# Second and fourth weight sums of the up projection on GpSimd instead of VectorE

## What was changed

The sums 2 and 4 of pair `NPLAIN + 2` and later go to GpSimd's queue, between the tail copies of one step and the head copies of the next; those of the first two pairs stay on VectorE. The waits are the same semaphores as before. 17 pairs are affected.

```diff
@@ GpSimd @@
+        def sum_2(n):
+
+            e, r = pair_set(n), sum_set(n)
+            pool.wait_ge(sum_in[r], 2 * sum_count(n))
+            pool.wait_ge(vh_in[e], set_count(n))
+            pool.wait_ge(product, PRODUCT_NO[n - 2, 3])
+            nc.gpsimd.tensor_tensor(s24_raw[e][:, 0:512].rearrange("p (c w) -> p c w", c=2), s13_raw[r][:, 0:2, :],
+                                    v_high[e][:].rearrange("p (c w) -> p c w", c=2), ALU.add).then_inc(s24_made, 1)
+
+        def sum_4(n):
+
+            e = pair_set(n)
+            pool.wait_ge(s24_made, 2 * pair_no(n) - 1)
+            pool.wait_ge(g_in[e], set_count(n))
+            nc.gpsimd.tensor_tensor(s24_raw[e][:, 512:SLOT], s24_raw[e][:, 0:512], g_raw[e][:, 512:SLOT], ALU.add).then_inc(s24_made, 1)
+
         for n in range(3):
             conv_heads(n)
         add_to_v_low(NPLAIN)
         for n in range(FT):
             if n in (NPLAIN - 1, NPLAIN):
                 add_to_v_low(n + 2)
+            if NPLAIN < n < FT - 1:
+                sum_2(n + 1)
+                sum_4(n + 1)
             if n >= 1 and n + 2 < FT:
                 conv_heads(n + 2)
@@ VectorE @@
             if n > NPLAIN:
                 value_lo(n)
+            if n == NPLAIN:
+                sum_2(n + 1)
             if n + 1 < FT:
-                sum_2(n + 1)
                 sums_13_lo(n + 1)
             value_second(n)
-            if n + 1 < FT:
+            if n == NPLAIN:
                 sum_4(n + 1)
             f_product(n - 1)
```

## The computation

```python
def conv_ffn(h, conv_state, w_ffn_up, conv_w, conv_b, w_ffn_down):
    u = h @ w_ffn_up                      # D_MODEL 1024 -> 2 * D_FF = 5632
    T = u.shape[1]
    ext = jnp.concatenate([conv_state.astype(u.dtype), u], axis=1)
    c = conv_b + sum(conv_w[i] * ext[:, i:i + T] for i in range(CONV_W))
    g, val = c[..., :D_FF], c[..., D_FF:]
    f = (jax.nn.gelu(g, approximate=True) * val) @ w_ffn_down
    return f, ext[:, -(CONV_W - 1):]
```

## Where the time went without the edit

| | |
|---|---|
| median of three runs | 979.38 us |
| the profiled execution's own time, its span | 979.86 us, 978.1 us |
| TensorE busy | 955.3 us, 98% of the span |
| VectorE busy | 613.3 us, 63% |
| ScalarE busy | 433.0 us, 44% |
| GpSimd busy | 286.6 us, 29% |

### Its profile

The page is one execution under the profiler, slowest core; times in us unless marked ns, Lnnn a source line. Parts: engine busy times, 40 slices in busy tenths (PEclk is TensorE's granted clock), DMA queues, the critical chain, the costliest instruction groups (busy, mean ns, idle before and its releaser), DMA issues.

```text
span 978.1 us, 19388 instructions
## 1 busy us (share of the span) xinstructions
PE 955.3 (98%) x7546; PEld 845.0 (86%) x7546; DVE 613.3 (63%) x1052; ACT 433.0 (44%) x872; POOL 286.6 (29%) x412
## 2 busy tenths in 40 slices
PE   6999999999999999999999999999999999999997
PEld 4888787788999999999888778999999999777775
DVE  5455125445366886877117589899999999633235
ACT  6333323432444433333223475666666667433313
POOL 1102003143171334345301005355655561000200
PEclk9999999999999999999999999999999999999999
DMA  7534445455687767668925347588888883453853
GB/s 276 196 136 157 170 171 180 165 193 172 237 298 244 233 228 219 214 216 268 332 90 177 113 151 269 139 227 219 205 223 222 227 215 86 173 172 140 301 182 121
DMA packets 55655, 194.65 MB, mean 199 GB/s; under 512 B 8312, under 2 KB 14904, under 8 KB 54032
## 3 DMA queue, kind: packets, MB, share of 16 engines
q1 hardware_dynamic: 32336, 130.17, 39.0%
q0 software_dynamic: 23040, 63.07, 23.0%
q10 hardware_dynamic: 192, 0.20, 0.1%
HBM read 181.18 MB, written 56.27 MB: 243 GB/s over the span
## 4 chain that ended last, share of the span: by engine, by line
PE 76%; DVE 9%; DMA 8%; issue 3%; ACT 3%; POOL 1%; DVEq 0%; ACTq 0%; SPq 0%; POOLq 0%
PE bank L1698 11%; PE bank L1700 11%; PE bank L1699 11%; PE bank L2270 5%; PE bank L2272 5%; PE bank L2271 5%; PE bank L1785 4%; PE bank L1791 4%; PE bank L1790 4%; DMA qbc<-sample_queries 3%; PE bank L1717 3%; PE bank L1680 2%; DMA g_raw<-in_weights 1%; DVE prod L2600 1%; PE bank L2120 1%
## 5 line engine op out<-in xcount | busy, mean ns | idle before, releaser
L2399 DVE TENSOR_TENSOR wlo<-wraw,whi 128x1024 fp32r<-128x1024 f32 x94 | 114.8, 1222 | 257.3 <-ACT whi L1058 257.3
L1058 ACT ACTIVATE whi<-wraw 128x1024 fp32r<-128x1024 f32 x94 | 99.6, 1059 | 291.2 <-PE bank L1700 183.1
L1698 PE MATMUL bank<-whi,T1h 128*128 128x512 f32 (+1 forms) x288 | 113.4, 394 | 0.1
L1785 PE MATMUL bank<-T1h,whi 128*128 128x272 f32 x384 | 113.4, 295 | 0.0
L1791 PE MATMUL bank<-T1h,wlo 128*128 128x272 f32 x384 | 111.0, 289 | 0.0
L1790 PE MATMUL bank<-T1l,whi 128*128 128x272 f32 x384 | 110.4, 287 | 0.0
L1700 PE MATMUL bank<-whi,T1l 128*128 128x512 f32 (+1 forms) x288 | 109.9, 382 | 0.0
L1699 PE MATMUL bank<-wlo,T1h 128*128 128x512 f32 (+1 forms) x288 | 109.9, 381 | 0.0
L1785 PEld LDWEIGHTS bank<-T1h,whi 128*128 128x128 f32 x384 | 72.3, 188 | 4.8 <-issue 4.5
L1790 PEld LDWEIGHTS bank<-T1l,whi 128*128 128x128 f32 x384 | 72.4, 188 | 0.0
L1791 PEld LDWEIGHTS bank<-T1h,wlo 128*128 128x128 f32 x384 | 72.2, 188 | 0.0
(11 more groups left out here) (378 smaller groups left out, 2662.1 us busy)
## 6 DMA issues: line engine op xcount, KB each, us to landing
wraw<-in_weights SPq DMA_DIRECT2D x102, 512.0 KB, 4.6
out_s_kv_g<-in_cache_kv_g SPq DMA_DIRECT2D x64, 511.0 KB
qbc<-sample_queries POOLq DMA_DIRECT2D x48, 256.0 KB, 5.0
s_raw<-in_weights SPq DMA_DIRECT2D x38, 256.0 KB, 3.9
g_raw<-in_weights SPq DMA_DIRECT2D x19, 512.0 KB, 6.5
s_raw<-in_weights POOLq DMA_DIRECT2D x38, 256.0 KB, 7.1
kvk<-in_cache_kv_g POOLq DMA_DIRECT2D x32, 256.0 KB, 4.2
kvv<-in_cache_kv_g POOLq DMA_DIRECT2D x16, 512.0 KB, 8.0
```

The costliest lines, as they stand in the source:

```text
L1058: nc.scalar.activation(w_halves(s)[0], w_source(s), ACT.Copy).then_inc(w_hi, 1)
L1698: one = mm(P[i][:, 0:w], xh, Wh, start=st, stop=False)
L1785: one = mm(dst, Wh, Th[:, k, c], start=k == 0, stop=False)
L2399: v.tensor_tensor(lo, w_source(s), hi.bitcast(F), ALU.subtract).then_inc(w_lo, 1)
```

## A guess before measuring

TensorE was taken to bound the stage. Worst case 2.11 less 1.37 and 0.2, 0.54 us a pair, 9 us over 17 pairs; a third, 3 us, on 979.4 gave 982.4 us, range 979.0 to 989.0.

## On the chip

The kernel now needs 0.98% more time.

The kernel after takes 989.31 us, the median of four runs (988.61 to 989.64), against 979.5 us (979.01 to 980.17) for the kernel before in the same comparison: a ratio of 1.0098, 95% interval 1.0086 to 1.0110. The change costs 9.8 us. The profiled execution took 988.61 us, with a span of 986.7 us, against 978.1 us before.

The account below looks back on a forecast made before the run.

Parts of the forecast that it names:

- the lateness that the forecast also named: Low halves of the first and third sums wait for the second sum, which GpSimd makes late; no separate size given.
- TensorE sets the pace, so there is next to nothing to win.: Stage of summed pairs: TensorE works 29.92 us of 30, VectorE 28.40, so a faster VectorE fills no TensorE idle time.
- What VectorE has left is 0.2 us a pair: VectorE's wait ahead of the gate's first half, ended by TensorE's product: 2.2 us over 11 pairs.
- The two engines exclude one another in both directions.: While both read SBUF, VectorE and GpSimd block each other; two GpSimd sums hold VectorE up to 2.11 us a pair.
- GpSimd would be shut out between back-to-back instructions: VectorE's back-to-back instructions keep GpSimd out, making the second sum late for the first and third sums' low halves; no size.
- Some of the up to 2.11 us a pair: Part of the two GpSimd sums' hold-up falls on VectorE's PSUM reads or idle time; likeliest loss 3 us.
- the worst case of 9 us: Over 17 pairs: hold-up 2.11 us less 1.37 saved and 0.2 idle, 0.54 us a pair.
- The discount: Taking a third of the 9 us worst case as likeliest, 3 us, for hold-up falling on PSUM reads or idle time.
- The bound of 2.11: Most that two GpSimd sums, 1.06 us for each 128x512, hold VectorE up in a pair: 2.11 us.

## Review

### Why the direction was right and the size was not

The forecast was a slower kernel, 982.4 us in a range of 979.0 to 989.0; measured were 989.31 us. The direction holds, and so does the main mechanism, GpSimd sums that shut VectorE out. The size was off by a factor of three, and the lateness that the forecast also named did not come.

The main cause: two additions of 128x512 a pair, moved to GpSimd, shut VectorE out while it has instructions with two SBUF inputs to run, and the four convolution taps of a pair take 5.57 us, in the mean of the 17 pairs, in place of 3.18. VectorE was saved 1.37 us and loses 2.39. About 0.5 us of the difference used up idle time that it had; the rest makes its pair 11.24 us long, and it replaces TensorE, whose quickest pairs take about 10.55, as the limit of the stage. From 10.65 us a pair to 11.24, 17 times, is 10 us, against 9.8 measured. With GpSimd instructions in the same places that only write, the kernel took 980.5 us against 979.6, and the taps their old 0.79 us. With both sums left on VectorE and two additions of 128x448, on which nothing depends, given to GpSimd in each pair, it took 1000.6 us.

- *TensorE sets the pace, so there is next to nothing to win.* Right. With the GpSimd instructions that only write, VectorE had lost its two sums at no cost, and the interval of the time reaches no further than 0.14% above the kernel before.
- *What VectorE has left is 0.2 us a pair, the wait ahead of the first half of the gate (2.2 us over 11 pairs).* Too little: in the kernel before there are two more waits in the stretch that this was read from, 655 to 775 us.

```profile
L2978 DVE TENSOR_TENSOR s_low<-s_raw,s_high 128x1024 fp32r<-128x1024 f32 x11 | 13.5, 1225 | 1.1
...
L2950 DVE TENSOR_TENSOR g_low<-g_raw,g_high 128x1024 fp32r<-128x1024 f32 x11 | 13.4, 1221 | 2.7 <-ACT g_high L1513 2.7
```

With these it is 6.0 us over 11 pairs, 0.55 a pair. In the kernel after 0.4 us is left in that stretch.

- *The two engines exclude one another in both directions.* Right. It was read from one row of the kernel before, a GpSimd product that took 1.86 us in place of 1.06 under a VectorE subtraction; the other direction was an inference. It is now measured: a tap beside one sum takes 1.82 to 1.89 us in place of 0.79, and 448 columns cost 0.90 us for each couple of taps. The Trainium skill (SBUF — State Buffer, Who interferes with whom) has a VectorE instruction with two SBUF inputs contend with a GpSimd instruction that reads SBUF, and not with one that only writes. The traces agree on both: 1.03 to 1.10 us of waiting beside a reading sum, and a subtraction of 1.23 us undisturbed beside a fill of 0.95.
- *GpSimd would be shut out between back-to-back instructions, and the second sum would come late.* Wrong. VectorE's idle time ahead of the instruction that needs the second sum is 0.0. Just before the taps VectorE reads PSUM; in one pair of the kernel after GpSimd's tail copies were done at 709.41 us and that read ended at 709.44, so that the sum starts with the first tap and goes first. With the second sum alone on GpSimd it did come late in one of the 17 pairs, by 1.5 us. And lateness would have cost little: in the run whose GpSimd instructions only fill, VectorE waited 11.6 us for the first of them over the stage, and the time did not move.
- *Some of the up to 2.11 us a pair for which two sums hold VectorE up falls on idle time or on instructions that read PSUM, so a third of the worst case of 9 us, 3 us, is the likeliest.* This is the step that failed. A third of the worst case stands for 1.75 us of hold-up a pair (0.18 of loss, 1.37 saved, 0.2 of idle time). The taps grew by 2.39, and in none of the 17 pairs by less than 2.06: both sums came under the taps, in full. The discount had no row behind it. The bound of 2.11 was itself 0.28 too low. That the worst case of 9 us lies near the measured 9.8 is luck, since the idle time was taken 0.35 too low as well: 2.11 us with 0.55 of idle time gives 0.19 us a pair, 3 us.
- What makes up the 0.28 us beyond 2.11 was no part of the forecast, and is partly shown. The second sum holds VectorE for longer when GpSimd has work unfinished ahead of it. With tail copies that only write, the taps took 5.35 us. With the tail copies moved ahead of the DMA issue, so that the issue stood directly ahead of the sums, they took 6.22 us and the kernel 998.9 in all; in the last pair of that run, which has no issue there, they took 5.31. The same issue alone leaves two taps at their 1.50 us. Whether a waiting sum already shuts VectorE out, or something else stretches it, was not isolated.

The loss is not proportional to what was moved. With the second sum alone on GpSimd the kernel took 982.4 us, under a third of the loss for half of the move, because one sum used up most of VectorE's reserve, 6.0 us of idle time over 11 pairs in the kernel before (2.0 us were left, 1.5 of them one wait for the second sum), and the other found little of it. In the same way half a microsecond a pair taken from VectorE's other work gave back less than half of the loss (985.3 us): the taps vary by pair, and a pair that is done early waits for TensorE.

### What to carry to other kernels

Work given to GpSimd is not free for VectorE: if it reads SBUF while VectorE runs instructions with two SBUF inputs, put its whole duration on VectorE's account and compare it with what VectorE saves (here 1.06 us for 0.68 saved) and with all the idle time that it has. First see whether the stage would gain from a faster VectorE at all; this one has TensorE busy 29.92 us of 30. And when the rows give a worst case, a discount on it needs a row of its own, such as a wait or a PSUM read that the moved work will provably fall on.

### What was not expected of the hardware

- A GpSimd addition can hold VectorE for longer than it works. With nothing ahead of it, a sum of 512 columns cost the taps 1.03 to 1.10 us; standing behind an unfinished DMA issue, the two sums together took the four taps from 3.18 to 6.22 us.
- Small GpSimd instructions alone cost VectorE nothing: in the kernel before, tail copies of 2 and 16 columns and DMA issues ran beside the taps for the whole stage, and the taps stayed at 0.795 us. It was the copies that waited: one of 16 columns took 2.34 us in the mean of the stretch from 655 to 775 us, and 0.20 us in the kernel after where VectorE read PSUM.

```profile
L990 POOL COPY cv_tail<-u 128x16 f32<-128x16 f32 x23 | 44.1, 2341 | 0.0
...
709.21 0.20 POOL L990 COPY cv_tail<-u 128x16 f32<-128x16 f32 x1
```
